# SSD ring tiles of 268 columns with their halo, evicted by one VectorE instruction, and the HGRN gate's norm-weight products moved to the head stage

**Profiler page.** One profiled execution on the slowest core, in us unless ns is written; L12 is line 12 of the kernel. 1 busy time (PEld: TensorE's weight loads), 2 busy tenths in 40 slices (PEclk: granted clock), 3 DMA queues, 4 the chain that ended last, 5 costly groups with the idle time before them and its releaser, 6 DMA issues. The chain is left out here.

```text
span 893.0 us, 15252 instructions; the slowest of 8 cores (887.6 to 893.0 us)
## 1 busy us (share of the span) xinstructions
PE 848.0 (95%) x5949; PEld 794.3 (89%) x5949; DVE 688.7 (77%) x1009; ACT 504.6 (57%) x776; POOL 286.0 (32%) x194
## 2 busy tenths in 40 slices
PE   5898999999999999999999998889999999899997
PEld 5898999999999999998798896689999997668885
DVE  5777888887888885568879998575565678989996
ACT  6433444344334343456765867755655557678875
POOL 0972233342333334300000000437565647820000
PEclk9999999999999999999999999999999999999999
DMA  8421242432331415434724336462223226999994
GB/s 271 131 84 66 74 133 69 124 108 66 121 100 64 125 48 164 157 105 131 221 87 142 117 120 182 149 212 72 80 87 95 72 72 193 310 324 336 331 333 173
DMA packets 37654, 130.62 MB, mean 146 GB/s; under 512 B 4176, under 2 KB 4432, under 8 KB 37456
## 3 DMA queue, kind: packets, MB, share of 16 engines
q1 hardware_dynamic: 37584, 129.66, 46.1%
HBM read 129.12 MB, written 0.52 MB: 145 GB/s over the span
## 5 line engine op out<-in xcount | busy, mean ns | idle before, releaser
L1849 POOL TENSOR_TENSOR wlo<-raw,whi 128x1024 fp32r<-128x1024 f32 (+4 forms) x110 | 207.7, 1896 | 477.0 <-ACT whi L945 476.8
L945 ACT ACTIVATE whi<-raw 128x1024 fp32r<-128x1024 f32 (+3 forms) x264 | 242.1, 937 | 131.7 <-PE slot L674 71.1
L624 PE MATMUL slot<-x_parts,whi 128*128 128x266 f32 (+2 forms) x1376 | 234.6, 290 | 12.2 <-DVE x_parts L1303 9.4
L1271 DVE TENSOR_TENSOR wlo<-raw,whi 128x1024 fp32r<-128x1024 f32 (+2 forms) x180 | 197.0, 1127 | 27.2 <-ACT whi L945 25.7
L624 PEld LDWEIGHTS slot<-x_parts,whi 128*128 128x128 f32 (+1 forms) x1376 | 196.0, 189 | 16.0 <-DVE wlo L1271 12.4
L624 PE MATMUL slot<-x_parts,wlo 128*128 128x266 f32 (+2 forms) x688 | 147.2, 288 | 0.0
L624 PEld LDWEIGHTS slot<-x_parts,wlo 128*128 128x128 f32 (+1 forms) x688 | 110.1, 189 | 0.2
L674 PE MATMUL slot<-x_parts,whi 128*128 128x266 f32 x408 | 77.2, 286 | 2.4 <-DVE u L1366 2.4
L674 PEld LDWEIGHTS slot<-x_parts,whi 128*128 128x128 f32 x408 | 64.1, 189 | 2.6 <-issue 2.6
L945 ACT ACTIVATE whi<-s 128x512 fp32r<-128x512 f32 (+1 forms) x51 | 39.4, 772 | 45.7 <-PE slot L624 22.5
L674 PE MATMUL slot<-x_parts,wlo 128*128 128x266 f32 x204 | 58.6, 287 | 0.0
(11 more groups left out here) (317 smaller groups left out, 1791.5 us busy)
## 6 DMA issues: line engine op xcount, KB each, us to landing
raw<-w_all SPq DMA_DIRECT2D x198, 512.0 KB, 5.3
raw<-w_core SPq DMA_DIRECT2D x16, 512.0 KB, 4.9
raw<-w_all SPq DMA_DIRECT2D x16, 384.0 KB, 3.4
raw<-w_all SPq DMA_DIRECT2D x16, 320.0 KB, 3.1
h<-x_in SPq DMA_DIRECT2D x8, 266.0 KB, 7.3
row<-rvec SPq DMA_DIRECT2D x1, 2088.0 KB, 10.3
mat<-cmat SPq DMA_DIRECT2D x1, 576.0 KB, 5.3
y_own<-y SPq DMA_DIRECT2D x2, 256.0 KB, 2.5
```

The source lines that it names most:

```text
L624: mm = pe.matmul(s[0:m, BANK * bank:BANK * bank + c], w[b % RING][:, m * i:m * (i + 1)], x(i, u, u + c), start=(i == 0 and n == 0), stop=( ...
L945: ins = act.activation(whi[b % RING][:, c], src, ACT.Copy)
L1271: ins = dve.tensor_tensor(wlo[b % RING][:, v], src[:, 0:v.stop - v.start], whi[b % RING][:, v].bitcast(F32), sub)
L1849: ins = pool.tensor_tensor(wlo[b % RING][:, v], src[:, v.start - c.start:], whi[b % RING][:, v].bitcast(F32), ALU.subtract)
```

**Starting point.**

| | before |
|---|---|
| timed runs, median (lowest to highest), us | 905.95 (896.14 to 906.65) |
| profiled execution, us | 895.84 |
| its span on the slowest core, us | 893.0 |
| TensorE matmul busy, us (share) | 848.0 (95%) |
| VectorE busy, us (share) | 688.7 (77%) |
| ScalarE busy, us (share) | 504.6 (57%) |
| GpSimd busy, us (share) | 286.0 (32%) |

**Reference program.**

```python
h = h + 0.5 * swiglu(rmsnorm(h, ffn1_norm), ...)
proj = rmsnorm(h, mix_norm) @ w_in
z, xbc, dt_raw, hq, hf, hi, hg, gates = split(proj)
# SSD branch: a centred depthwise convolution of 5 taps over the tokens, then the chunked scan
xbc = silu(depthwise_conv_centred(xbc, conv_w, conv_b))
branch_a = rmsnorm(ssd(xbc, dt) * silu(z), ssd_norm) @ ssd_w_proj
# HGRN2 branch: the gate is multiplied with the norm's weights
o = hgrn2(hq, hf, hi)
o = o * rsqrt(mean(o * o) + EPS) * hg_norm
branch_b = (o * silu(hg)) @ hg_w_proj
h = h + (sigmoid(ga) * branch_a + sigmoid(gb) * branch_b) @ w_out
h = h + 0.5 * swiglu(rmsnorm(h, ffn2_norm), ...)
y = rmsnorm(h, final_norm)
```

**Change tried.** The input's ring gets two columns at each end that repeat its other end, as the factors `rs` do: GpSimd copies the columns of the input, VectorE those of `rs`. From the second SSD tile on, the eleven tiles of full width are computed over these 536 columns, 268 to a bank, and read out in one VectorE instruction instead of three. The two products of the HGRN gate with the norm's weights (128 x 512 each) leave their places behind the `hg` tiles in the SSD stage for the places behind the `hi` tiles of heads 3 and 4.

```diff
+RING_W = T + 2 * PAD
...
-        x_parts = sb("x_parts", [P, 2, KT, T], F32R)
+        x_ring = sb("x_ring", [P, 2, KT, RING_W], F32R)
+        x_parts = x_ring[:, :, :, PAD:PAD + T]
...
-        rs = sb("rs", [P, T])
+        rs_ring = sb("rs_ring", [P, RING_W])
+        rs = rs_ring[:, PAD:PAD + T]
...
+        def two_ring(ps):
+            return ps[:, :].rearrange("p (u n) -> p u n", n=BANK)[:, :, 0:RING_W // 2]
+        def by_two_ring(v):
+            return v.rearrange("p (u n) -> p u n", n=RING_W // 2)
...
+            ROUND = ((0, RING_W // 2, 0), (RING_W // 2, RING_W // 2, 1))
+            ring_hi, ring_lo = (lambda i, u, v: x_ring[:, 0, i, u:v]), (lambda i, u, v: x_ring[:, 1, i, u:v])
...
                     elif kind == "ssd":
-                        if a[1] < 3:
-                            ring_tile(arg, x_hi, x_lo, FULL, ready=(lambda i: pe.wait_ge(xl_ok, KT + i + 1)) if a == (0, 0) else None)
+                        if a == (0, 0):
+                            ring_tile(arg, x_hi, x_lo, FULL, ready=lambda i: pe.wait_ge(xl_ok, KT + i + 1))
+                        elif a[1] < 3:
+                            if a == (0, 1):
+                                pe.wait_ge(x_ends, 2)
+                            ring_tile(arg, ring_hi, ring_lo, ROUND)
...
-                if q < 3:
+                if q < 3 and i:
+                    n = T
+                    dve.tensor_tensor(by_two_ring(ci[:, :]), two_ring(s), by_two_ring(rs_ring[:, :]), mul).then_inc(slot_free[t % 2], 1)
+                elif q < 3:
                     n = T
                     own.add(dve.tensor_tensor(by_two(ci[:, PAD:PAD + T]), two(s), by_two(rs[:, :]), mul))
...
                 elif name == "norm2":
                     dve.wait_ge(const_got, 32)
                     dve.wait_ge(rs_ok, 2)
+                    own.add(dve.tensor_copy(rs_ring[:, 0:PAD], rs_ring[:, T:PAD + T]))
+                    own.add(dve.tensor_copy(rs_ring[:, PAD + T:], rs_ring[:, PAD:2 * PAD]))
                     ssd_in(0)
...
                         dve.tensor_copy(hm["dc"][a % 2][:, :], hm["ex"][a % 2][:, 63:EB_B + 65:129]).then_inc(dc_ok, 1)
+                        if a in (3, 4):
+                            n = a - 3
+                            dve.wait_ge(*read_out(TILE["hg", n]))
+                            c = slice(TW * n, TW * (n + 1))
+                            own.add(dve.tensor_tensor(m["shg"][:, c], m["shg"][:, c], row[:, RHG + TW * n:RHG + TW * (n + 1)], mul))
...
-                    elif kind == "hg":
-
-                        dve.wait_ge(*read_out(arg))
-                        c = slice(TW * a, TW * (a + 1))
-                        own.add(dve.tensor_tensor(m["shg"][:, c], m["shg"][:, c], row[:, RHG + TW * a:RHG + TW * (a + 1)], mul))
...
+                if name == "norm2":
+                    pool.wait_ge(xl_ok, 2 * KT)
+                    for to, at in ((0, T), (PAD + T, PAD)):
+                        pool.tensor_copy(x_ring[:, :, :, to:to + PAD], x_ring[:, :, :, at:at + PAD]).then_inc(x_ends, 1)
```

More of the change, by code:

```diff
@@ L479, in build @@
         lb_sub, lb_exp = sem("lb_sub"), sem("lb_exp")
-        strict_ok = sem("strict_ok")
+        strict_ok, x_ends = sem("strict_ok"), sem("x_ends")
         conv_ok, co_ok, rseg_ok, xw_ok, xd_ok, cbd_ok, wy_ok, y_ok = (
```

**Effect.** Faster: a run takes 0.57% less time than it did.

| | before | after |
|---|---|---|
| median of all timed runs, us | 900.16 (14 runs) | 893.19 (14 runs) |
| lowest, us | 895.67 | 892.54 |
| ratio | | 0.9943, 95% interval 0.9921 to 0.9964 |
| span of the slowest core in the profiled execution, us | 893.0 | 890.3 |

The change made the kernel faster by 0.57%, about 5 us. In some runs of every version two or more cores show a mean granted clock near 0.96 or lower over the whole run, where the others show 0.99, so the median of the runs in which all eight cores have 0.98 or more is given as well and called the full-clock median: 896.25 us before (9 of the 31 runs made beside the experiments) and 892.75 us after (9 of 14), 3.5 us less.

The account below looks back on a forecast made before the run. TensorE was taken as nearly always busy in the SSD stage, stopped by VectorE's late weights. Savings 2.0 + 1.2 - 0.5 - 0.3 = 2.4 us, counted as about 2 from the lower end (896.14 us), gave 894.5 us, range 889 to 905.

Parts of the forecast that it names:

- The merged read-outs: SSD stage, VectorE: removing one eviction, less four wider columns and a handover, saves 0.18 us a tile, 2.0 us in eleven.
- the gate products: Two products leave the SSD stage: 0.60 us for the one in the chain, 1.2 us for both; hidden in the head stage.
- the wider tiles: TensorE's ring matmuls: two more columns than 266 in 528 matmuls cost 0.5 us.
- VectorE's order: SSD stage: late low halves of weight blocks stop TensorE, so VectorE time saved ahead can come back, up to 8.8 us.
- The handover behind the wide instruction: VectorE, after the merged read-out taken as 0.71 us: 0.04 us before the next instruction.
- The copies: Start of the SSD stage: two small VectorE copies at 0.15 us cost 0.3 us; GpSimd's run while TensorE works on other tiles.

**Why the prediction was right in its direction and small in its size.**

The main cause of the gain, as far as the runs assign it, was not in the forecast: the new storage of the input made the ring matmuls faster, 11.80 instead of 11.89 us for 96 of them, or 0.9 ns each, which makes about 1.2 us in 1,300 of them. The gate product at the end of the SSD stage, taken from VectorE, brought another 0.6 us: TensorE's wait there fell from 3.02 to 2.42 us. The merged read-outs brought TensorE 0.8 us, but in the profiled execution its clock took that back: the time from the `dt` tile to the last token tile of the SSD groups was 139.95 us after and 139.84 us before, mean over the cores.

The forecast said 894.5 us, a gain of about 2 us from the lower end of the runs before. Measured were 893.19 us as the median, and in the runs with all cores at 0.98 of the clock or more 892.75 us against 896.25 us, a gain of 3.5 us. From the first matmul to the last the profiled executions differ by 2.6 us, mean over the cores. That the forecast came near is in part luck: the read-outs and the gate products were to bring 3.2 us and brought 1.4 us, part of which was lost again, the wider tiles were to cost 0.5 us and cost nothing that shows, and the storage was put at nothing. Point by point:

- That VectorE's order decides when TensorE goes on in the SSD stage was right. With the three read-outs put back, and all else of the change kept, TensorE's wait near 430 us rose from 1.22 or 1.23 us to 1.35 us on all eight cores, as it was before the change; with the gate products alone put back, the wait near 547 us rose from 2.42 or 2.43 us to 3.02 or 3.03 us.
- The merged read-out was forecast to save 0.18 us a tile, 2.0 us in eleven. It saves 0.12 us (0.93 us to 0.81 us from the read-out's start to the first tap's), which is 1.3 us. Of this 0.8 us arrived at TensorE, compared between cores whose clock fell equally often in those stages: 0.26 us from the `dt` tile to the second SSD group, 0.54 us from there to the last token tile of the groups. The handover behind the wide instruction was taken as 0.04 us and is 457.95 - 457.14 - 0.71 = 0.10 us. The two removed products lasted 0.15 us each, but the second began 0.07 us after the first, and the first before the wide one had ended. By the Trainium skill, page "VectorE: DVE Perf Modes", section "The DRAIN you can't avoid", a VectorE instruction that is not held back until the earlier ones have finished may start before the one ahead of it is through; the trace agrees with these 0.07 us.
- The gate products were forecast at 1.2 us, 0.60 us each. Moved alone they shortened TensorE's wait at the end of the SSD stage by 0.60 us on every core, and all of it is the second product's, which stood in the chain ahead of the weight block whose buffer the next load waits for; the first, at 511 us, was worth nothing. In the head stage they hid, as forecast: with 0.68 us each at 658.0 and 677.7 us, the pieces of 96 matmuls around them stayed at 11.79 to 11.81 us.
- The step that failed is the price of the wider tiles: 0.5 us was forecast as lost on TensorE. In the trace a matmul of 268 columns starts 123.65 ns before the next one, mean over the ring tiles, one of 266 columns 122.98 ns in the same kernel, but 123.87 ns in the kernel before. So the wider tiles' matmuls are no slower than those they replace. Against the matmuls of 266 columns beside them the two columns do cost 0.7 ns each time, 0.35 us in 528 matmuls, but the storage that they need made each of the about 1,300 plain ring matmuls that stayed as they were 0.9 ns faster, 1.2 us. That the storage does it is shown by the kernel with the storage alone, whose instructions were those of before: its pieces of 96 matmuls are 11.79 to 11.82 us. The first feed-forward part, which holds no other change, is 0.55 us shorter there, 0.85 to 1.1 us in the three kernels with the wider tiles, and 0.00 us with the gate products alone, each time with half the length of the stretches at a granted clock of 0.5 taken off.
- The copies were forecast at 0.3 us. In the changed kernel the two on VectorE start at 395.90 us and the read-out behind them at 396.05 us, so 0.15 us; TensorE shows no wait for GpSimd's copies.
- Not forecast: TensorE's clock gave part back. After a wait for a weight block of 2.2 to 2.3 us, which stands on every core of both kernels near 470 us, it runs at a granted 0.5 for 3.4 us on six of the eight cores of the changed kernel and on one before. On the cores of the changed kernel this lengthened the time from the second SSD group to the last token tile of the groups from 93.6 us to between 94.5 and 94.8 us, so 0.9 to 1.3 us on a core. With the merged read-out the clock fell there on 13 of 16 cores of two kernels, with separate ones on 6 of 26 of four; why is not shown.

What stays open: the ratio's 5 us are 1.5 us more than the medians of the runs with all cores at 0.98 or more show, and those medians 0.9 us more than the traces do; no run here assigns these differences to a part of the change. Of the 2.6 us of the traces the storage's 1.2 us and the product's 0.6 us leave 0.8 us, in which the places where the clock fell have a part: four cores of the kernel before have a stretch at 0.5 inside the head stage, near 602 us, and two of the changed kernel, and such cores take 1.5 to 2.1 us longer there than the others. With the gate products alone moved, three such runs have a median 2.3 us under that of the kernel before, where the trace assigns the products 0.6 us. Also open is what in the storage makes the matmuls faster.

**What to carry to other kernels.**

Price a removed instruction by the distance from start to start that it leaves, not by its own duration: two products of 0.15 us were worth 0.12 us together. Of equal work taken from an engine, only that ahead of the next wait counts, and here the product just before a buffer was freed was worth 0.6 us, one 33 us earlier nothing. A changed row pitch of an operand is a change to every instruction that reads it: measure that alone before crediting the rest. Where the clock fell on some cores and not on others, compare cores on which it fell equally often: taking off half of each stretch made 0.8 us into 1.1 us here.

**What the runs showed of the hardware that was not expected.**

The time of a TensorE matmul depends on where its moving operand, here the input, lies. With rows of 532 columns 96 matmuls of 266 columns took 11.89 us, with rows of 536 and a start two columns in 11.80 us, in each of the kernels with that storage. Within a ring tile the two halves differ as well: a matmul whose operand starts at a multiple of 16 bytes from the start of the input's storage is followed by the next after about 122 ns in both storages, one that starts 8 bytes behind such a multiple after about 125 ns before and 124 ns after. No run here varied that by itself, so it is an observation and not yet a rule. It isn't the row pitch alone either: the matmuls that read `ah_row`, a buffer whose shape the change leaves as it was, went from 124.5 to 123.6 ns from start to start in each of the kernels with the new storage.
